# Every second tile from the tenth on as three fp32r products of split operands, in an eight-core decoder layer

**Profiler page.** The page is one execution under the profiler, slowest core; times in us unless marked ns, Lnnn a source line. Parts: engine busy times, 40 slices in busy tenths (PEclk is TensorE's granted clock), DMA queues, the critical chain, the costliest instruction groups (busy, mean ns, idle before and its releaser), DMA issues.

```text
span 197.5 us, 3748 instructions; the slowest of 8 cores (193.7 to 197.5 us)
## 1 busy us (share of the span) xinstructions
PE 182.3 (92%) x1546; PEld 181.9 (92%) x1546; DVE 106.5 (54%) x356; ACT 34.4 (17%) x86; POOL 10.8 (5%) x30
## 2 busy tenths in 40 slices
PE   0199999999999999999999999999999999999970
PEld 0199999999999999999999999999999999999970
DVE  0524379768989999999789901344101002331114
ACT  3203200100200121100301110423334122001120
POOL 0000000000000000300200000000000000003442
PEclk9999999999999999999999999999999999999998
DMA  5999999999999999998998998998999796000002
GB/s 148 247 337 314 347 335 337 343 337 347 330 347 342 347 315 338 350 307 287 345 279 314 295 282 335 257 314 287 252 330 285 275 325 247 3 0 3 0 0 107
DMA packets 8080, 52.30 MB, mean 265 GB/s; under 512 B 896, under 2 KB 1152, under 8 KB 2176
## 3 DMA queue, kind: packets, MB, share of 16 engines
q1 hardware_dynamic: 7776, 51.54, 79.4%
q10 hardware_dynamic: 288, 0.53, 0.7%
HBM read 51.27 MB, written 0.79 MB: 264 GB/s over the span
## 4 chain that ended last, share of the span: by engine, by line
PE 92%; DMA 4%; DVE 1%; DVEq 0%; ACT 0%; SPq 0%; issue 0%
PE bank L429 92%; DMA ring<-w_first 4%; PE stat L408 1%; DVE rinv_h L396 0%; DVEq L61 0%; DVE h L400 0%; ACT root_h L244 0%; SPq L144 0%; ACT sq L242 0%; DVE h L343 0%
## 5 line engine op out<-in xcount | busy, mean ns | idle before, releaser
L429 PE MATMUL bank<-z,ring 128*128 128x129 f32 (+2 forms) x1088 | 126.5, 279 | 0.0
L429 PEld LDWEIGHTS bank<-z,ring 128*128 128x128 f32 x1088 | 126.4, 191 | 0.0
L288 DVE SCALAR_TENSOR_TENSOR conv_sum<-ua,cst,conv_sum 128x128 f32<-128x128 f32 x232 | 62.0, 348 | 0.0
L429 PE MATMUL bank<-xg,ring 128*128 128x159 f32 x64 | 11.9, 358 | 9.3 <-DMA ring<-w_first 9.3
L429 PEld LDWEIGHTS bank<-xg,ring 128*128 128x128 f32 x64 | 11.6, 240 | 9.3 <-DMA ring<-w_first 9.3
L429 PE MATMUL bank<-gate_b,ring 128*128 128x129 f32 x128 | 14.8, 274 | 0.0
L339 DVE TENSOR_TENSOR mix_a<-bank,mix_a 128x129 f32<-128x129 f32 x8 | 2.3, 293 | 22.9 <-PE bank L429 22.9
L429 PEld LDWEIGHTS bank<-gate_b,ring 128*128 128x128 f32 x128 | 14.6, 191 | 0.0
L429 PE MATMUL bank<-conv_a,ring 128*128 128x129 f32 x128 | 14.5, 274 | 0.0
L429 PE MATMUL bank<-merged,ring 128*128 128x129 f32 x128 | 14.5, 274 | 0.0
L429 PEld LDWEIGHTS bank<-conv_a,ring 128*128 128x128 f32 x128 | 14.4, 191 | 0.0
(11 more groups left out here) (70 smaller groups left out, 73.3 us busy)
## 6 DMA issues: line engine op xcount, KB each, us to landing
ring<-w_halves SPq DMA_DIRECT2D x46, 1024.0 KB, 9.0
ring<-w_first SPq DMA_DIRECT2D x4, 512.0 KB, 9.5
x<-x_t SPq DMA_DIRECT2D x1, 640.0 KB, 6.4
y_t<-h SPq DMA_DIRECT2D x1, 258.0 KB, 2.1
y_t<-h ACTq DMA_DIRECT2D x1, 258.0 KB, 2.1
state_t<-state ACTq DMA_DIRECT2D x1, 256.0 KB, 8.1
cst<-consts SPq DMA_DIRECT2D x1, 152.0 KB, 12.8
past_s<-past SPq DMA_DIRECT2D x1, 128.0 KB, 20.4
```

The source lines that it names most:

```text
L288: V.scalar_tensor_tensor(out=out, in0=u, scalar=const(j, C_WA + i), in1=acc, op0=ALU.mult, op1=ALU.add).then_inc(conv_step, 1)
L429: last = T.matmul(psum(t), ring[:, t // 2 % HALVES, t % 2, k, :], src[:, k, src.shape[2] - width(t):], start=(k == 0), stop=(k == K - 1))
```

**Old kernel.**

- time, median of 3: 198.21 us
- the profiled execution's own time: 199.32 us
- span of its slowest core (5): 197.5 us, cores 193.7 to 197.5 us
- mean granted clock of the cores: 0.992 to 0.996
- busy: TensorE, VectorE, ScalarE, GpSimd: 182.3, 106.5, 34.4, 10.8 us
- read from HBM: 51.27 MB, 264 GB/s over the span
- share of the chain that ended last: PE 92%, DMA 4%, DVE 1%

**Computes.**

```python
z = rmsnorm(h, norm_g)
proj = jnp.einsum('btd,de->bte', z, w_in)            # w_in: 1024 x 9216
a_val, a_glu, a_gate, b_h, b_c, b_b, b_gate, m_a, m_b = jnp.split(proj, SPLIT_IDX, axis=-1)
u_a = a_val * jax.nn.sigmoid(a_glu)
c_a, new_buf_a = causal_dwconv(buf_a, u_a, conv_a_w)   # width 31
c_a = layernorm(c_a + conv_a_b, ln_a_g, ln_a_b)
y_a = jax.nn.silu(c_a) * jax.nn.silu(a_gate)
u_b = b_c * b_h
c_b, new_buf_b = causal_dwconv(buf_b, u_b, conv_b_w)   # width 3
y_b = b_b * c_b * jax.nn.silu(b_gate)
merged = (jax.nn.sigmoid(m_a) * jnp.einsum('btc,cd->btd', y_a, w_pa)
          + jax.nn.sigmoid(m_b) * jnp.einsum('btc,cd->btd', y_b, w_pb))
h = h + jnp.einsum('btd,de->bte', merged, w_out)
y = rmsnorm(h, final_norm_g)
```

**Patch.** 44 of the 96 tiles, the odd ones from number 9 on, are computed from split operands. ScalarE copies a tile's raw weights (128 x 1,024) to float32r (`w_high`), GpSimd subtracts that from the raw weights (`w_low`), into two rings of 6, five tiles ahead of use. The moving operand is split likewise, the high part by ScalarE, the low part by VectorE. TensorE multiplies high by high, high by low and low by high for each of the 8 blocks: 24 matmuls with one more column than before, the front column being a filler. `sig` and `xg` share memory with `y_high` and `y_low`. A slot of the ring is free once its split tile's `w_low` is made. Some taps move between stages, and the square and the root of the layer norm stand a few tiles elsewhere in ScalarE's order.

```diff
+SPLIT = [t for t in range(len(TILES)) if t >= 9 and t % 2]
+PARTS, AHEAD = 6, 5
...
+        w_high, w_low = sb_split("w_high", PARTS, K, P), sb_split("w_low", PARTS, K, P)
...
+            return bank[t % BANKS][:, front:front + width(t)]
...
-                    sp.wait_ge(tile_done, PER // 2 * (i - HALVES + 1))
+                    for t in (2 * (i - HALVES), 2 * (i - HALVES) + 1):
+                        if t in SPLIT:
+                            sp.wait_ge(w_low_ready, part(t) + 1)
+                        else:
+                            sp.wait_ge(tile_done, t + 1)
...
+            for t, (kind, j) in enumerate(TILES):
+                if t + AHEAD in SPLIT:
+                    p = part(t + AHEAD)
+                    pool.wait_ge(w_high_ready, p + 1)
+                    G.tensor_tensor(w_low[:, p % PARTS, :, :], raw(t + AHEAD), w_high[:, p % PARTS, :, :].bitcast(F32), ALU.subtract)\
+                        .then_inc(w_low_ready, 1)
...
+            def high_part(t):
+                p = part(t)
+                wait_loaded(act, t // 2)
+                if p >= PARTS:
+
+                    act.wait_ge(tile_done, SPLIT[p - PARTS] + 1)
+                A.activation(w_high[:, p % PARTS, :, :], raw(t), ACT.Copy).then_inc(w_high_ready, 1)
+
+            def moving_high(name, dst, src, js):
+                n = src.shape[2]
+                A.activation(dst[:, js, dst.shape[2] - n:], src[:, js, :], ACT.Copy).then_inc(high_ready[name], 1)
...
             for t, (kind, j) in enumerate(TILES):
                 if emptied(t)[0]:
                     empty(t)
+                if t >= PER and t + AHEAD in SPLIT:
+                    high_part(t + AHEAD)
...
+            def moving_low(name, dst, src, high, js, n):
+                dve.wait_ge(high_ready[name], n)
+                first = dst.shape[2] - src.shape[2]
+                V.tensor_tensor(dst[:, js, first:], src[:, js, :], high[:, js, first:].bitcast(F32), ALU.subtract)\
+                    .then_inc(low_ready[name], 1)
...
-                    conv_taps(6 if t < AT["bh", 0] else 5)
+                    conv_taps({"glu": 6, "val": 6, "bh": 5, "bc": 4, "bgate": 5, "bb": 4}.get(kind, 5))
...
+                if split:
+                    pe.wait_ge(w_low_ready, part(t) + 1)
...
+                columns = width(t) + split
...
+                    if not split:
+                        last = T.matmul(psum(t), raw(t)[:, k, :], src[:, k, src.shape[2] - width(t):], start=(k == 0), stop=(k == K - 1))
+                        continue
+
+                    blocks = 2 if name == "m" else PER
+                    if k % blocks == 0:
+                        pe.wait_ge(low_ready[name], k // blocks + 1)
+                    products = ((w_high, high), (w_high, low), (w_low, high))
+                    for n, (w, rows) in enumerate(products):
+                        last = T.matmul(bank[t % BANKS][:, 0:columns], w[:, part(t) % PARTS, k, :], rows[:, k, rows.shape[2] - columns:],
+                                        start=(k == 0 and n == 0), stop=(k == K - 1 and n == len(products) - 1))
```

More of the change, by code:

```diff
@@ L10 @@
 F32 = mybir.dt.float32
+F32R = mybir.dt.float32r
 CORES = 8
@@ L63, in sb, with sb_split @@
             return ctx.enter_context(nc.sbuf_tensor(name, [P, *shape], F32))
+        def sb_split(name, *shape):
+            return ctx.enter_context(nc.sbuf_tensor(name, [P, *shape], F32R))
         def sem(name):
             return ctx.enter_context(nc.semaphore(name))
-        x, xg, z, sq = sb("x", K, TX), sb("xg", K, TZ), sb("z", K, TZ), sb("sq", K, TZ)
+        x, z, sq = sb("x", K, TX), sb("z", K, TZ), sb("sq", K, TZ)
         cst = sb("cst", K, CONSTS)
         ring = sb("ring", HALVES, PER // 2, K, P)
-        sig, ua = sb("sig", K, TZ), sb("ua", K, TZ)
+        w_high, w_low = sb_split("w_high", PARTS, K, P), sb_split("w_low", PARTS, K, P)
+        ua = sb("ua", K, TZ)
         bh, ub = sb("bh", K, TB), sb("ub", K, TB)
@@ L88, in program @@
         ones, eps, table = sb("ones", P), sb("eps", 2), sb("table", 1)
+        z_high, z_low = sb_split("z_high", K, 1 + TZ), sb_split("z_low", K, 1 + TZ)
+        with nc.sbuf_tensor("sig", [P, K, TZ], F32) as sig, nc.sbuf_tensor("xg", [P, K, TZ], F32) as xg:
+            pass
+        y_high, y_low = sb_split("y_high", K, 1 + TS), sb_split("y_low", K, 1 + TS)
         bank = [ctx.enter_context(nc.psum_tensor(f"bank{i}", [P, 512], F32)) for i in range(BANKS)]
@@ L110, in program @@
             sem("h_squared"), sem("h_added"), sem("h_summed"), sem("h_root"), sem("h_rinv"), sem("hg_ready"), sem("y_ready"), sem("y_last_ready"))
+        w_high_ready, w_low_ready, front_ready = sem("w_high_ready"), sem("w_low_ready"), sem("front_ready")
+        high_ready, low_ready = ({name: sem(f"{name}_{part}_ready") for name in ("z", "yb", "ya", "m")} for part in ("high", "low"))
         state_ready, state_stored, y_stored = sem("state_ready"), sem("state_stored"), sem("y_stored")
@@ L132, in psum, with raw, part @@
         def psum(t):
-            return bank[t % BANKS][:, 0:width(t)]
+            front = t in SPLIT
+            return bank[t % BANKS][:, front:front + width(t)]
+        def raw(t):
+            return ring[:, t // 2 % HALVES, t % 2, :, :]
+        def part(t):
+            return SPLIT.index(t)
         def per_token(row, n):
@@ L166, in _ @@
             G.memset(ones[:, :], 1.0 / D).then_inc(pool_const, 1)
[L168 to L183, removed]
+            for t, (kind, j) in enumerate(TILES):
[4 more added lines that the diff above has]
+                        .then_inc(w_low_ready, 1)
+                if kind == "bgate":
+                    if j == 0:
+                        pool.wait_ge(convb_step, TAPS_B * K)
+                        pool.wait_ge(sampleb_step, 4)
+                    wait_emptied(pool, t)
+                    G.tensor_tensor(gate_b[:, j, :], conv_b[:, j, :], gate_b[:, j, :], ALU.mult).then_inc(gated_ready, 1)
+                if kind == "out":
+                    wait_emptied(pool, t)
+                    G.tensor_tensor(hg[:, j, :], h[:, j, :], const(j, C_FINAL).broadcast_to([P, TS]), ALU.mult)\
+                        .then_inc(hg_ready, 1)
+                    if 0 < j < K - 1:
+                        pool.wait_ge(h_squared, j + 1)
+                        if j > 1:
+                            pool.wait_ge(h_added, j - 1)
+                        G.tensor_tensor(h_sum[:, :], sq[:, 0, 0:TS] if j == 1 else h_sum[:, :], sq[:, j, 0:TS], ALU.add)\
+                            .then_inc(h_added, 1)
             pool.wait_ge(h_rinv, 1)
@@ L209, in _, with front_columns @@
                 A.activation(sig[:, j, :], glu0[:, j, :], ACT.Sigmoid).then_inc(sig0_ready, 1)
+            def high_part(t):
[7 more added lines that the diff above has]
+                A.activation(dst[:, js, dst.shape[2] - n:], src[:, js, :], ACT.Copy).then_inc(high_ready[name], 1)
+            def front_columns(*parts):
+                for dst in parts:
+                    A.activation(dst[:, :, 0:1], z[:, :, 0:1], ACT.Copy).then_inc(front_ready, 1)
+            act.wait_ge(z_ready, 2)
+            front_columns(z_high, z_low)
+            for half in range(2):
+                moving_high("z", z_high, z, slice(KH * half, KH * (half + 1)))
             for t, (kind, j) in enumerate(TILES):
@@ L213, in _ @@
                     empty(t)
+                if t >= PER and t + AHEAD in SPLIT:
+                    high_part(t + AHEAD)
+                if kind == "bb" and j % PER == PER - 1:
+                    wait_emptied(act, t)
+                    if j == PER - 1:
+                        front_columns(y_high, y_low)
+                    moving_high("yb", y_high, yb, slice(j + 1 - PER, j + 1))
+                if (kind, j) in (("agate", PER + 1), ("ma", 0)):
+                    half = kind == "ma"
+                    act.wait_ge(ya_ready, half + 1)
+                    moving_high("ya", y_high, ya, slice(PER * half, PER * (half + 1)))
+                if kind == "pa" and j % 2:
+                    act.wait_ge(merged_ready, j + 1)
+                    moving_high("m", z_high, merged, slice(j - 1, j + 1))
                 if (kind, j) == ("bh", 0):
@@ L226, in _ @@
                     A.dma_start(state_t, state[:, :]).then_inc(state_stored, 16)
-                if (kind, j) == ("mb", K - 1):
+                if (kind, j) == ("pb", 3):
                     act.wait_ge(centered, 1)
                     A.activation(sq[:, :, 0:TS], conv_a[:, :, :], ACT.Square).then_inc(c_squared, 1)
+                if (kind, j) == ("pb", K - 1):
                     act.wait_ge(var_done, 1)
@@ L391, in _ @@
                     normalise()
+                if (kind, j) == ("val", 0):
+                    for half in range(2):
+                        moving_low("z", z_low, z, z_high, slice(KH * half, KH * (half + 1)), half + 1)
+                if kind == "mb" and j in (1, 3):
```

(25 more changed lines are left out.)

**Estimate beforehand.** The prediction took TensorE to bound the kernel: 198.2 us, less 17.6 us saved on 44 split tiles, plus 3 us of waits, gives 183.6 us, range 175 to 204 us.

**Outcome.** The edit cost 19.4% of the run time.

The kernel after takes 236.76 us (median of 8 runs, 236.29 to 237.12), the one before 198.38 us on the same chips: a ratio of 1.1935, 95% interval 1.192 to 1.1949. It is 38.4 us slower.

What follows compares the result with a forecast made beforehand.

Steps and rivals of the forecast that it cites:

- The step that failed: TensorE, 44 split tiles: an fp32r product of 130 columns is one pass, 57 ns, so a tile takes 1.37 us.
- The 3 ns: TensorE: overhead added to each record beyond its streamed columns, about 3 ns, carried over to each fp32r product.
- the saving: TensorE, on the path that sets the end: 44 split tiles save 0.40 us each, 17.6 us in all.
- The waits, taken as 3 us: Waits where GpSimd limits in places, VectorE defers taps and weight transfers run just behind: 3 us added.
- the sum: Whole kernel: 198.2 us less 17.6 us saved on TensorE plus 3 us of waits, 183.6 us.
- GpSimd as the next limit: GpSimd: subtracting 1,024 elements takes 3.2 to 4.6 us against TensorE's 3.14 us a tile pair, so it probably limits in places.
- ScalarE's copy: ScalarE: copies 1,024 weight elements per split tile; a pass over 1,032 took 1.07 us, and it has room.
- VectorE and the transfers: VectorE, busy 37.9 of 40 us, can defer taps; weight transfers need 151 us for 51.3 MB, just behind.
- The way to a slower kernel: TensorE: an fp32r product of so few columns costs 110 ns, adding 39 us, 237 us; slower in all had 0.29.

**Why the prediction was wrong.**

The prediction said 183.6 us (range 175 to 204) and gave 0.68 to a faster kernel; the change cost 38.4 us, 198.4 to 236.8 us.

**The main cause: the load of four-byte weights paces each fp32r product at 110 ns, so 24 products take 2.63 us where a float32 tile took 1.77 us.** With only 64 of the 128 weight columns loaded in 22 of the 24 products, and the fp32r moving operand left alone, a product stepped by 62 ns and the kernel took 192.0 us. With all parts in bfloat16 a product stepped by 57 ns and the kernel took 184.5 us. With all split work kept but the tiles computed in float32 it took 200.3 us, so 36.5 of the 38.4 us come with the products themselves. Some 3 of these (0.07 us for each of some 40) lie in the float32 tiles between the split ones, which took 1.84 us in place of 1.77.

**The step that failed** was "if one product is one pass, it takes 54 + 3 = 57 ns": one cycle at 2.4 GHz for each of 130 moving columns, and 3 ns on top. The pass is right in kind: with 288 to 512 moving columns an fp32r product grew by 0.44 ns a column, about one cycle at 2.4 GHz. But a product is a pass and a weight load, which overlap, and the longer sets the step. The load was put at nothing, and it measured 108 to 111 ns: that was the step for all widths from 66 to 224 columns. The 3 ns were too few as well. With the load halved, the step was 62 ns at 130 columns and 74 ns at 160, so an fp32r pass has 7 to 8 ns on top of its columns. By that alone, 44 x 24 x 5 ns = 5 us of the saving would have been missing (an estimate).

The Trainium skill (TensorE: Matmul & The Clock Gate, Back-to-back issue gap) says too that the spacing of matmuls in a stream is set by both operations. These runs agree, with 108 ns at 66 moving columns of fp32r and 232 ns at 512. The 81 ns that the same section states for matmuls of 128 columns they do not bear out: two-byte products of 130 columns stepped by 57 ns, four-byte ones by 110. By the Trainium skill (TensorE: Matmul & The Clock Gate, LDWEIGHTS (loading the stationary operand)), a load takes its columns / 1.2 in ns, which makes an estimate of 107 ns for 128 columns. The fp32r step of 108 ns at 66 moving columns agrees. The Trainium skill (TensorE: Matmul & The Clock Gate, Weight-path perf modes) says that the fast weight load is on where 128 weights are loaded and the type is not FP32. The bfloat16 products agree: they stepped by 57 ns, so their load takes no more than that.

**Why the rows allowed the mistake.** The 110.5 ns of a float32 record of 129 columns were read as two passes (107.5 ns) and 3 ns of overhead. That reading is borne out by the float32 tiles of 159 columns, at 136 ns a record in the changed kernel (132.5 + 3.5). But a weight load of 108 ns fits under it unseen, as two passes over 129 columns and one load of 128 happen to be nearly equal. The profile before did have a row for the loads:

```profile
L429 PEld LDWEIGHTS bank<-z,ring 128*128 128x128 f32 x1088 | 126.4, 191 | 0.0
```

Its busy time does not tell what paces. TensorE's loads were busy for 181.9 us and its matmuls for 182.3 us, but with bfloat16 parts, where the load paces no product, the two were nearly as close (164.1 and 165.8 us); a record of a load took 98 ns there while a product started every 57 ns, so the records of loads overlap too. The length of one load does give a hint: 191 ns here, 192 for the fp32r weights, 135 with half of the columns and 98 in bfloat16. The 64 columns less are 56 to 57 ns, so 128 columns would be some 113 ns as an estimate.

**The waits, taken as 3 us**, were of about the right size for a kernel with 57 ns products. The one with bfloat16 parts took 184.45 us for the 183.6 us of the sum. Its TensorE was busy 16.5 us less than before and waited 1.9 us for operands between its start and the closing norm. In the changed kernel TensorE waited for no split operand at all.

**GpSimd as the next limit** was mis-sized. The subtraction of 1,024 elements was put at 3.2 to 4.6 us, scaled from passes of 129 and 258 elements; it took 2.37 us. From 0.43 us at 129 elements to 2.37 us at 1,024 a pass grows by 2.2 ns an element, which leaves some 0.15 us that does not grow (an estimate over two kinds of two-operand passes). The 1.15 us at 258 elements lie above that line, and why was not tried. ScalarE's copy, read off a pass of like size at 1.07 us, took 1.05 us.

**VectorE and the transfers** were judged as not binding, and were not, but for a reason that the prediction did not have: the slower TensorE left them more time. VectorE was busy 31.9 of the 40 us from 60 to 100 us instead of 37.9, and the transfers' share there fell from 1.00 and 0.99 to 0.79 and 0.72. With bfloat16 parts, where TensorE was as fast as forecast, 12% of the chain that ended last went through VectorE, for 1% before the change.

**The way to a slower kernel** was named with its number, 110 ns a product and 237 us. But it was hung on the moving columns being so few, with no cause given, and got a part of a chance of 0.29. That the number came out so close is in part luck. A width of 160, 194 or 224 columns changed nothing; it is the load that sets the time, and a pass only shows once it is longer than the load.

**What to carry to other kernels.**

The cost of a matmul is the longer of its pass and its weight load. Before replacing one slow matmul by several fast ones, count the weight loads. A weight-load row that is as full as the matmul row proves nothing either way; compare the length of one load record between types and widths, or halve the weight columns in a trial and see whether the step moves.

With four-byte weights a load of 128 columns costs about 108 ns, so an fp32r product of up to 224 moving columns costs 108 to 111 ns whatever its width. Three of them are 330 ns at 130 columns, where the two records of a float32 matmul of 129 are 221 ns. A float32 record grew by 0.85 ns a column between 129 and 159 columns (110.5 to 136 ns). Carried on, that makes three products (333 ns at 194 columns) cheaper only from about 195 columns (an estimate that no run tried). With fewer, two-byte parts are the thing to try where their precision is enough. Fewer loads of the same weights are another, as `w_high` is loaded twice for each block here; that was not tried.

Scale the cost of a long elementwise pass from a long one in the profile, not from short ones.

**What the runs showed of the hardware.**

- An fp32r product with 128 weight columns steps by 108 ns at 66 moving columns, 111 at 224, 119 at 256, 232 at 512. In bfloat16, the step is 57 ns at 130 columns.
- With 64 fp32r weight columns the step is 62 ns at 130 moving columns and 74 ns at 160: the pass shows. It lies 7 to 8 ns over columns / 2.4 there, 12 ns at 256 columns and 18 ns at 512; in bfloat16 at 130 columns it is 3 ns. Why it grows was not tried.
- A float32 tile between split tiles took 1.84 us for 1.77 us among its own kind, both after fp32r and after bfloat16 tiles. After fp32r products of 256 to 512 columns it took 1.78 to 1.79 us, so the extra goes with narrow products before it; its cause was not tried.
- In a kernel whose fp32r products had 34 to 512 moving columns, by kind of tile, TensorE's granted clock fell although the engine was never idle. These are stretches of its slowest core: start and end, length, busy us (x records) of TensorE matmul, weight load, VectorE, ScalarE, GpSimd, then clock, DMA share, GB/s:

```profile
30.00:32.00 2.00, 2.00 (x21) 2.00 (x19) 2.00 (x9) 1.25 (x2) 0.43 (x2) 1.00 1.03 332
32.00:34.00 2.00, 2.00 (x16) 2.00 (x16) 2.00 (x9) 0.31 (x1) 2.00 (x1) 0.86 1.03 360
34.00:36.00 2.00, 2.00 (x9) 2.00 (x8) 2.00 (x9) 0.00 (x0) 0.06 (x1) 0.50 0.97 336
```

Until 32.8 us it had run a tile of 34-column products. Then the clock was 0.50 (1.2 GHz), and the float32 tile of 159 columns took 3.82 us instead of the 2.27 us that it took on cores 0 and 3. Over this tile and the next three the dip cost some 3 us on this core. Four of the eight cores, on both dies, show it; the other four ran the same tiles at 1.00, so what makes the clock fall is not shown. A tile of 66 columns later, at 48.22 us, ran at 1.00.
